# Gates of a two-block transformer: both halves of x as one matmul operand

**Profiler page.** The page is one execution under the profiler, slowest core; times in us unless marked ns, Lnnn a source line. Parts: engine busy times, 40 slices in busy tenths (PEclk is TensorE's granted clock), DMA queues, the critical chain, the costliest instruction groups (busy, mean ns, idle before and its releaser), DMA issues.

```text
span 1870.1 us, 29654 instructions
## 1 busy us (share of the span) xinstructions
PE 1795.5 (96%) x12304; PEld 1480.8 (79%) x12304; DVE 1116.6 (60%) x2049; ACT 833.7 (45%) x1436; POOL 69.6 (4%) x76
## 2 busy tenths in 40 slices
PE   7999999999899999999989999999999999999998
PEld 6788885555678899555548899989998889989997
DVE  5876773233678867433248666774447577675445
ACT  5545442232445444323226465344445555344442
POOL 2000000000000000000001000001001000000011
PEclk9999999999999999999999999999999999999999
DMA  7426669999653385899984434445554533355552
GB/s 290 158 91 240 229 238 411 421 420 420 242 185 113 135 324 203 346 420 421 421 341 168 159 114 157 158 165 197 182 185 153 203 132 120 135 197 180 182 196 73
DMA packets 61052, 426.64 MB, mean 228 GB/s; under 512 B 6960, under 2 KB 7104, under 8 KB 11888
## 3 DMA queue, kind: packets, MB, share of 16 engines
q1 hardware_dynamic: 59760, 421.65, 59.6%
q0 software_dynamic: 432, 1.82, 0.3%
q10 hardware_dynamic: 720, 1.19, 0.2%
HBM read 423.59 MB, written 1.05 MB: 227 GB/s over the span
## 4 chain that ended last, share of the span: by engine, by line
PE 81%; DVE 14%; ACT 4%; issue 1%; POOL 1%; DMA 0%; DVEq 0%; ACTq 0%; POOLq 0%
PE bank L1147 63%; PE scp L1147 14%; DVE WSl L1516 4%; ACT SC L2182 1%; PE bank L1390 1%; DVE sm L1672 1%; ACT WSh L2126 1%; PE bank L1249 1%; PE bank L1276 1%; DVE scp L1670 1%; POOL sm L2374 1%; PE bank L1223 1%; DVE sm L1473 0%; DVE XTl L1781 0%; DVE SC L1684 0%
## 5 line engine op out<-in xcount | busy, mean ns | idle before, releaser
L1516 DVE TENSOR_TENSOR WSl<-ring,WSh 128x1024 fp32r<-128x1024 f32 (+3 forms) x404 | 459.7, 1181 | 179.6 <-ACT WSh L2126 179.4
L2126 ACT CAST WSh<-ring 128x1024 fp32r<-128x1024 f32 (+3 forms) x404 | 390.2, 1020 | 157.9 <-PE scp L1147 88.0
L1147 PE MATMUL bank<-XTh,WSh 128*128 128x256 f32 x1216 | 348.2, 286 | 4.3 <-DVE GT L1796 2.5
L1147 PE MATMUL bank<-XTl,WSh 128*128 128x256 f32 x1216 | 344.7, 283 | 0.0
L1147 PE MATMUL bank<-XTh,WSl 128*128 128x256 f32 x1216 | 344.5, 283 | 0.0
L1147 PEld LDWEIGHTS bank<-XTh,WSh 128*128 128x128 f32 x1216 | 234.0, 192 | 7.5 <-DVE WSl L1516 4.1
L1147 PEld LDWEIGHTS bank<-XTl,WSh 128*128 128x128 f32 x1216 | 234.1, 192 | 0.2
L1147 PEld LDWEIGHTS bank<-XTh,WSl 128*128 128x128 f32 x1216 | 233.9, 192 | 0.0
L1147 PE MATMUL bank<-WSh,XTh 128*128 128x512 f32 (+4 forms) x544 | 203.1, 373 | 12.4 <-DVE WSl L1516 10.7
L1147 PE MATMUL bank<-WSh,XTl 128*128 128x512 f32 (+4 forms) x544 | 201.0, 370 | 0.0
L1147 PE MATMUL bank<-WSl,XTh 128*128 128x512 f32 (+4 forms) x544 | 200.8, 369 | 0.0
(11 more groups left out here) (310 smaller groups left out, 2666.9 us busy)
## 6 DMA issues: line engine op xcount, KB each, us to landing
ring<-wts SPq DMA_DIRECT2D x222, 1024.0 KB, 4.8
A<-wts SPq DMA_DIRECT2D x64, 1024.0 KB, 14.2
V<-wts SPq DMA_DIRECT2D x30, 1024.0 KB, 15.5
WSF<-wts SPq DMA_DIRECT2D x24, 1024.0 KB, 16.0
SC<-wts SPq DMA_DIRECT2D x16, 1024.0 KB, 15.5
PT<-wts SPq DMA_DIRECT2D x14, 1024.0 KB, 16.5
H<-wts SPq DMA_DIRECT2D x12, 1024.0 KB, 16.0
ring<-wts SPq DMA_DIRECT2D x8, 584.0 KB, 5.3
```

The source lines that it names most:

```text
L1147: return nc.tensor.matmul(dst, lhsT, rhs, start=start, stop=stop)
L1516: nc.vector.tensor_tensor(lo[:, c], buf[:, c], hi[:, c].bitcast(F32), ALU.subtract).then_inc(*lo_done.inc(("block", i)))
L2126: nc.scalar.copy(hi[:, c], buffers[s.buffer][:, c]).then_inc(*hi_done.inc(("half", i, k)))
```

**Starting point.**

| | us |
|---|---|
| median of 3 runs | 1873.83 (1873.68 to 1877.28) |
| the profiled execution | 1872.17, its span 1870.1 |
| PE busy (TensorE matmul) | 1795.5, 96% of the span |
| DVE busy (VectorE) | 1116.6, 60% |
| ACT busy (ScalarE) | 833.7, 45% |
| PE's share of the chain that ended last | 81% |
| DVE's share of that chain | 14% |
| ACT's share of that chain | 4% |

**Task.**

```python
# first block
h = x @ w_in
dq, dkk, dv, sq, sk, sv, iq, ik, iw, ga, gb = jnp.split(h, points, axis=-1)
...
merged = jax.nn.sigmoid(ga) * (ya @ w_bd) + jax.nn.sigmoid(gb) * (yb @ w_bs)
return merged @ w_out
# second block
merged = (jax.nn.sigmoid(g_mla) * (o_mla @ w_branch_mla)
          + jax.nn.sigmoid(g_moba) * (o_moba @ w_branch_moba)
          + jax.nn.sigmoid(g_ret) * (o_ret @ w_branch_ret))
return merged @ w_out
```

**Patch.** The tiles XTh and XTl become the two planes of one tile XB. In a gate, each of the two results of 128x256 now has a bank of its own, taken as two halves of 256 columns: the high weights times both planes of XB go into the whole bank as one operand of 512 columns, and the low weights times the high plane are added into the first half. ScalarE copies the second half into GT, VectorE adds the first half to it there and frees the bank, and when both results of the block are in GT, ScalarE takes tanh of them in place. mlp_up and ret_gate keep the former form.

```diff
--- before.py
+++ after.py
@@ -291,7 +291,7 @@
 
         def block(j):
             i = self.take((w, (l,), 0, KD, c0 + 256 * j, c0 + 256 * (j + 1)))
-            self.add("gate", l=l, g=g, c=j, i=i, u=self.bank("act"), src=src, use=use)
+            self.add("gate", l=l, g=g, c=j, i=i, u=[self.bank("dve") for _ in range(2)], src=src, use=use)
             self.release(i)
         return [lambda j=j: block(j) for j in range(4)]
 
@@ -768,7 +768,8 @@
         WS = [[nc.alloc_sbuf_tensor_at(f"WS{i}{j}", [P, BLK], F32R, offset=ws_at + 4 * BLK * (2 * j + n)) for n, i in enumerate("hl")]
               for j in range(PAIRS)]
         X = sb("X", T, D)
-        XT = [sb(f"XT{i}", KD, S, dt=F32R) for i in "hl"]
+        XB = sb("XB", 2, KD, S, dt=F32R)
+        XT = [XB[:, i] for i in range(2)]
         FA = sb("FA", 4096, dt=F32R)
         A = sb("A", 36 * 256)
         STA = A[:, 0:2048]
@@ -1151,6 +1152,15 @@
                 mm(dst, l_[0], r_[1], False, False)
                 return mm(dst, l_[1], r_[0], False, stop)
 
+            def mm_both(bank_, wh, wl, k, first, last):
+
+                both = bank_[:, :].rearrange("p (i s) -> p i s", i=2)
+                if first:
+                    mm(both, wh, XB[:, :, k, :], True, False)
+                    return mm(both[:, 0, :], wl, XT[0][:, k, :], False, False)
+                mm(both[:, 0, :], wl, XT[0][:, k, :], False, False)
+                return mm(both, wh, XB[:, :, k, :], False, last)
+
             def spread(dst, name, l, c0, n):
                 pe.wait_ge(dve_done, "rows")
                 for c in range(c0, c0 + n, 256):
@@ -1189,7 +1199,17 @@
                             names += [("read", i)] + ([("FA", s.fa)] if s.name == "w_out" and s.h else [("XT", s.xt)] if s.name == "rq" and s.h else [])
                         if names:
                             last.then_inc(*pe_done.inc(*names))
-                elif s.kind in ("gate", "mlp_up", "ret_gate"):
+                elif s.kind == "gate":
+                    w = halves(i)
+                    pe.wait_ge(lo_done, "block", i)
+                    for m in range(2):
+                        bank_free(u[m])
+                        for k in range(KD):
+                            pe.wait_ge(dve_done, *s.src, k // 2)
+                            wh, wl = cut(w, k, slice(m * P, (m + 1) * P))
+                            last = mm_both(bank[u[m] % 4], wh, wl, k, k == 0, k == KD - 1)
+                        last.then_inc(*pe_done.inc(("bank", u[m]), *([("read", i)] if m else [])))
+                elif s.kind in ("mlp_up", "ret_gate"):
                     w = halves(i)
                     pe.wait_ge(lo_done, "block", i)
                     bank_free(u)
@@ -1785,6 +1805,12 @@
                         dve.wait_ge(act_done, s.name, l, s.j)
                         nc.vector.tensor_tensor(lo, bank[u % 4][:, 0:s.n * S].rearrange("p (c s) -> p c s", c=s.n), hi.bitcast(F32),
                                                 ALU.subtract).then_inc(*dve_done.inc(("bank", u), *names))
+                elif s.kind == "gate":
+                    for m in range(2):
+                        g_ = GT[:, 2 * s.c + m, :]
+                        dve.wait_ge(act_done, "low_gate", s.g, l, s.c, m)
+                        nc.vector.tensor_tensor(g_, g_, bank[u[m] % 4][:, 0:S], ALU.add).then_inc(
+                            *dve_done.inc(("bank", u[m]), ("added_gate", s.g, l, s.c)))
                 elif s.kind == "branch":
                     first = s.src in ("oa", "o0")
                     for m in range(2):
@@ -2245,10 +2271,13 @@
                     act.wait_ge(pool_done, "pow", "attn", l, 1)
                     nc.scalar.activation(H[:, 1, :], X[:, 1, :], ACT.Copy, scale=RMS[:, 1, 1:2]).then_inc(*act_done.inc(("scaled", l)))
                 elif s.kind == "gate":
-                    act.wait_ge(pe_done, "bank", u)
                     act.wait_ge(freed("GT", s.use - 1), "GT", s.use - 1)
-                    nc.scalar.activation(GT[:, 2 * s.c:2 * s.c + 2, :], fm(u), ACT.Tanh, scale=0.5).then_inc(
-                        *act_done.inc(("bank", u), ("gate", s.g, l, s.c)))
+                    for m in range(2):
+                        act.wait_ge(pe_done, "bank", u[m])
+                        nc.scalar.copy(GT[:, 2 * s.c + m, :], bank[u[m] % 4][:, S:2 * S]).then_inc(*act_done.inc(("low_gate", s.g, l, s.c, m)))
+                    g_ = GT[:, 2 * s.c:2 * s.c + 2, :]
+                    act.wait_ge(dve_done, "added_gate", s.g, l, s.c)
+                    nc.scalar.activation(g_, g_, ACT.Tanh, scale=0.5).then_inc(*act_done.inc(("gate", s.g, l, s.c)))
                 elif s.kind == "merged":
                     for j in (2 * s.h, 2 * s.h + 1):
                         act.wait_ge(dve_done, "branch", s.last, l, j)
```

**Effect.** The kernel now needs 1.4% more time.

The changed kernel takes 1901.68 us (median of 4 runs, 1900.45 to 1903.31), the kernel before in the same comparison 1873.76 us. The ratio is 1.0145, with a 95% interval of 1.0127 to 1.0163: slower by some 28 us. The profiled executions have spans of 1901.5 us and 1870.1 us, 31.4 us apart, since the one profiled before is among the fastest of its kernel and the one after the slowest of its four, so differences read from the traces are some 3.5 us larger than those of the medians.

What follows compares the result with a forecast made beforehand. TensorE was taken to bound back-to-back gates, VectorE the attention stretches before them. From 1873.8 us, 6 off for matmuls, 4 added for adds and 6 for stalls gave about 1878 us, 8 times in 10 between 1867 and 1890.

Steps and rivals of the forecast that it cites:

- The gain of the matmuls: TensorE's gate blocks: a trio falls from 0.36 to 0.345 us, at most 9 us over 640 trios, about 6 us exposed.
- The cost of an add: VectorE in each gate block: an estimated 0.35 us for an add of 256 columns, 0.7 us a block.
- the exposed part of all adds: The 12 gate blocks in VectorE's stretches: adds of 8 us at most, perhaps half exposed, entered as 4 us.
- the size of the stall: Attention: ScalarE stalls at a gate's tanh, TensorE waits for the probabilities; 1 to 3 us a spot, some 6 us together.
- the tail of attention: End of an attention block: moves 1 to 3 us because ScalarE stalls and TensorE waits for the probabilities.
- eight such spots: Eight attention blocks where a gate's tanh stands ahead of evictions, not all as tight: some 6 us together.
- The wait that was named: ScalarE in attention: the tanh waits for VectorE's add, ahead of the evictions of the transposed probabilities.
- the two banks: Each gate block: two banks where one served, listed among what is added, with no time of their own.

**Why the prediction was wrong.**

The main cause of the measured outcome: a gate's result now passes from TensorE to ScalarE, to VectorE and back to ScalarE, and each engine walks one fixed order, so the work behind these steps waits with them. With the wide matmuls kept and these hand-overs taken out (ScalarE takes tanh straight from the bank, and the low part of x is left out of the gate), the kernel took 1867.7 us against 1901.7 us, 34 us less. With the former form for the eight gate blocks inside the differential attention alone it took 1880.8 us, 21 us less.

**The gain of the matmuls was right.** The prediction had a trio of 0.36 us become a pair of 0.345, at most 9 us and some 6 of them exposed. A pair took 0.3475 us; the form alone made the kernel 8 us faster.

**The cost of an add was near, what it would expose was not shown.** The prediction had an estimate of 0.35 us for an add of 256 columns; it took 0.416. It put 4 us on the exposed part of all adds. In a kernel that keeps the copies and adds but uses narrow matmuls, one bank a block, a later tanh and an earlier indexer, 1881.9 us were measured, about 9 us over the kernel before. Its trace is 4.6 us late at the end of the first block and 4.0 us more at the end; how much of that is the adds and how much the waits that are left was not taken apart.

**The step that failed is the size of the stall.** The prediction said that the tanh, waiting for VectorE's add, would hold ScalarE, that "the tail of attention moves 1 to 3 us", and that eight such spots make "some 6 us together". In the first layer's differential attention alone the tail came 12.5 us late, in the second layer's 23.9 us late in all. In place of 6 us the new waits cost most of 34 us: against the narrow kernel with the change's hand-overs (1909.6 us), three edits that moved steps, freed banks and halved the number of copies and adds took 27.7 us off, with VectorE's and ScalarE's busy time nearly as it was. The wait that was named is real: ScalarE stood 8.93 us before one tanh. With the tanh alone put off by a step the kernel took 1895.7 us, 6 us less than the change. By the traces 1.8 us of that came in the first block and 6.2 in the second (the table below), there with a change of TensorE's clock for which the prediction had no term; so the agreement with "some 6 us" is in part luck. What the prediction missed stood beside it:

- VectorE had no step of its own in a gate; now its add waits for a gate's matmuls and ScalarE's copy, with ready work behind it. It stood idle for 2.36 us at the gate's first block, and TensorE later 4.05 us for what VectorE had put off.
- A block now takes two of four banks, and VectorE's late add frees them. The prediction lists the two banks among what is added and puts no price on them; TensorE waited 6.0 us in one layer and 5.4 in the other.
- TensorE's clock. Between the changed kernel and the one without hand-overs, which run the same matmuls, TensorE's idle time differs by 20.9 us and its busy time by 14.4 us. The granted clock was 0.50 in the gap of 5.90 us and for 4.2 us of work behind it, and a pair took 0.64 us there. The prediction had no term for it, though the kernel before ran at a mean granted clock of 0.990 and so had a clock to lose. By the mean granted clock of the two kernels (0.978 of 1901.5 us, 0.990 of 1866.2 us) and two levels, some 84 and 37 us ran at the lower one.

On the last point the Trainium skill (TensorE: Matmul & The Clock Gate, Terms) puts the penalty at the time spent throttled times the share of pulses that is missing. For the extra 46 us or so at half clock that is an estimate of 23 us; the traces show 14.4 us of longer busy time. TensorE was idle in a part of those stretches, as in the 5.90 us above, and the rule counts that time too.

**Why single repairs mislead.** Set against the changed kernel, the indexer's earlier place alone gave 2 us (not resolved) and the later tanh alone 6 us (the intervals touch). Set against the narrow form with two banks (256-column matmuls again, the change's hand-overs kept), one bank a block gave 4 us (not resolved), one bank and the late tanh together 20.6 us, and the indexer's place on top of them 7.2 us more. The form is worth 8 us with either eviction, so the differences can be compared. The table tells from the traces where each kernel lost its time: how late VectorE's last write into X in the first block came (at 995.26 us in the kernel before), and how much more was lost in the second block, up to the last output's DMA (1866.88 us in the kernel before).

| kernel | late at the end of the first block, us | lost in the second block, us |
|---|---|---|
| the change | 22.0 | 9.4 |
| the change, tanh later | 20.2 | 3.2 |
| the change, indexer's end earlier | 18.5 | 9.4 |
| gate ga as before, the others changed | -0.9 | 9.5 |
| narrow, the change's evictions | 26.2 | 12.0 |
| narrow, one bank | 17.5 | 15.7 |
| narrow, one bank, tanh later | 13.9 | 4.0 |
| narrow, one bank, tanh later, indexer's end earlier | 4.6 | 4.0 |

In the first block the holds stand in one row, and whoever takes one away finds the next: at the spot before gate block four, TensorE waited 6.0 us for a bank, and with one bank a block 2.49 us for probabilities whose eviction stood behind a tanh that waited 8.69 us. But that is not the whole of it. The later tanh earned most of its time in the second block (9.4 to 3.2 us), where the changed kernel ran at a granted clock of 0.50 from 1109.7 to 1116.5 us and the kernel with the later tanh at 1.00 in the same stretch of its work. And one bank a block took 8.7 us off the first block and put 3.7 us on the second, which the later tanh then took away with the rest. The total of a repair hid both; why one bank costs time in the second block was not tested.

The Trainium skill (Perfetto Trace Analysis, section Matmuls) advises that independent groups rotate through different PSUM banks so that their evacuation overlaps with the next matmuls, and says that larger matmuls are more efficient. The second agrees with the 0.3475 against 0.36 us here. The first was no help here where the evacuation was late: with two banks a block emptied by a busy engine, the rotation came round in two blocks and TensorE waited 6.0 us.

**What to carry to other kernels.**

Price a change of eviction by the place of each new step in its engine's fixed order, not by its duration: ask what ready work stands behind the new wait, which buffers stay held until it is over, and what the engine that waits in turn holds back. Here 80 adds of 0.42 us each and the copies before them cost 34 us in the whole kernel. A new wait of several us can be paid again in the clock of the work after it, as in the 14.4 us beside 20.9 us of idle time here. And when a repair gives little, look in its trace for the wait that took the old one's place, and for a second stretch that lost what the first one won, before calling its cause small.

**What was not expected of the hardware.**

Where matmuls follow one another without a wait, a 256-column fp32r matmul takes 0.120 us from start to start (0.36 us for three) and a 512-column one 0.227 us (a pair of 0.3475 us less 0.120). So two narrow ones cost 0.013 us more than a wide one over the same columns; the gain is real but small beside any wait.

The granted clock did not come back with the work. After TensorE's idle time from 99.3 to 103.4 us it was 0.50 from 105.4 to 109.4 us, though TensorE was busy for all 4.00 us of that stretch; the pairs that start at 106.42 and 107.06 us of the changed kernel are 0.64 us apart. Nor did it always wait for a long gap to fall: at 126.6 us it fell as a gap began, with TensorE busy for 0.40 us of the stretch from 124 to 126 us and for 0.51 us of that from 126.0 to 126.6.
